# The third tile between an expert's two FFN products is turned one weight unit earlier

## The diff under test

In each expert TensorE turns block 2 after unit 28 instead of after unit 29, and does unit 29, the last of block 1's down part, behind the transposes; the next expert's rows are turned behind unit 29, as before. Unit 29 reads places 6 and 7 of the split tile, block 2 is 6 places wide and writes places 0 to 5. On ScalarE and VectorE the upper and lower part of the turned tile are written ahead of the parts of unit 31 instead of behind them.

```diff
@@ ScalarE, in the loop over experts
                     silu(e, 2)
+                    split_hi(u0 + 31)
+                    hidden_hi(e, 2, 2)
                     split_hi(u0 + 32)
-                    hidden_hi(e, 2, 2)
                     if e < E - 1:
                         gathered_hi(e + 1)
                     split_hi(u0 + 35)
@@ VectorE, in the loop over experts
                     split_lo(u0 + 28)
                     times_up(e, 2)
+                    split_lo(u0 + 31)
+                    hidden_lo(e, 2, 2)
                     split_lo(u0 + 32)
-                    hidden_lo(e, 2, 2)
                     if e < E - 1:
                         gathered_lo(e + 1)
                     split_lo(u0 + 35)
@@ TensorE
-                def down(e, b):
+                def down(e, b, parts=None):
...
-                    for i in range(WIDTHS[b] // 256):
+                    for i in parts or range(WIDTHS[b] // 256):
...
@@ TensorE, in the loop over experts
                     expand(e, "up", 2)
-                    down(e, 1)
+                    down(e, 1, (0, 1, 2))
                     turn_hidden(e, 2, 2)
+                    down(e, 1, (3,))
                     if e < E - 1:
                         turn_rows(e + 1)
                     down(e, 2)
```

## What the kernel has to compute

```python
def swiglu(h, w_gate, w_up, w_down):
    return (jax.nn.silu(h @ w_gate) * (h @ w_up)) @ w_down

def moe_swiglu(h, router, w_gate, w_up, w_down):
    logits = (h @ router).astype(jnp.float32)
    top_v, top_i = lax.top_k(logits, TOP_K)
    probs = jax.nn.softmax(top_v, axis=-1)
    combine = jnp.sum(jax.nn.one_hot(top_i, N_EXPERTS, dtype=jnp.float32) * probs[..., None], axis=-2)
    out = jnp.zeros_like(h)
    for e in range(N_EXPERTS):
        out = out + combine[..., e:e + 1] * swiglu(h, w_gate[e], w_up[e], w_down[e])
    return out
```

## Baseline

| | |
|---|---|
| median of 3 runs | 1445.84 us (1444.29 to 1447.48) |
| the profiled execution's own time | 1444.62 us |
| its span in the profile | 1442.9 us |
| TensorE busy (matmuls) | 1398.5 us, 97% |
| VectorE busy | 1151.0 us, 80% |
| ScalarE busy | 888.9 us, 62% |
| stretch 700 to 1380 us, experts: TensorE, VectorE, ScalarE busy | 677.20, 619.07, 511.76 us of 680 |
| same stretch: granted TensorE clock, DMA | 1.00 of full, 360 GB/s |
| TensorE's only waits from 640 to 1400 us | on `expert_hiddenT_lo` (L1540), 4.1 us, 8 times, longest 1.3 us |
| SyncE's DMA issues, 700 to 1380 us, wait for | TensorE's use of a unit, 457.5 us, 230 times |
| ScalarE's waits from 700 to 1400 us | on TensorE alone; for `split_hi` 129.8 us, 165 times |

### One profiled run, no edit

How to read it: one execution, slowest core, us unless ns; L and a number is a source line. 1 busy time by engine, 2 the same in 40 slices (tenths; PEclk the granted TensorE clock), 3 DMA queues, 4 the chain that set the end, 5 groups by cost and what they waited for, 6 DMA issues and landing times.

```text
span 1442.9 us, 18660 instructions
## 1 busy us (share of the span) xinstructions
PE 1398.5 (97%) x7233; PEld 1185.7 (82%) x7233; DVE 1151.0 (80%) x1448; ACT 888.9 (62%) x1099; POOL 59.7 (4%) x89
## 2 busy tenths in 40 slices
PE   8999999999899999999999999999999999999986
PEld 7997778887799987888888888888888888888875
DVE  6666746645786578799999998998989989989886
ACT  6344434434544445477777777777777777777763
POOL 2200300000041000010000000000000000000000
PEclk9999999999999999999999999999999999999999
DMA  9844875555343224679999999999999999999931
GB/s 353 263 149 156 251 260 189 190 178 185 133 146 106 100 88 138 264 287 405 372 355 375 358 352 377 348 360 357 361 367 358 353 376 351 345 377 359 363 124 44
DMA packets 142426, 392.20 MB, mean 272 GB/s; under 512 B 13217, under 2 KB 40289, under 8 KB 142081
## 3 DMA queue, kind: packets, MB, share of 16 engines
q1 hardware_dynamic: 138096, 377.01, 72.0%
q0 software_dynamic: 3504, 12.13, 2.6%
q10 hardware_dynamic: 736, 1.84, 0.4%
HBM read 383.60 MB, written 7.34 MB: 271 GB/s over the span
## 4 chain that ended last, share of the span: by engine, by line
PE 90%; DVE 7%; ACT 2%; issue 1%; DMA 0%; DVEq 0%; ACTq 0%
PE bank L1637 27%; PE bank L1638 27%; PE bank L1639 27%; DVE weights_lo L1026 2%; PE bank L2121 1%; PE bank L1904 1%; PE bank L1979 1%; DVE hT_lo L1087 1%; PE bank L1891 1%; PE bank L1790 0%; PE bank L1894 0%; PE bank L2080 0%; PE bank L2081 0%; PE bank L1670 0%; DVE expert_hiddenT_lo L1540 0%
## 5 line engine op out<-in xcount | busy, mean ns | idle before, releaser
L1026 DVE TENSOR_TENSOR weights_lo<-raw_weights,weights_hi 128x1024 fp32r<-128x1024 f32 x708 | 828.0, 1224 | 96.7 <-ACT weights_hi L677 94.5
L677 ACT CAST weights_hi<-raw_weights 128x1024 fp32r<-128x1024 f32 x708 | 705.4, 1054 | 209.2 <-PE bank L1639 201.3
L1637 PE MATMUL bank<-weights_hi,gathered_hi 128*128 128x512 f32 (+1 forms) x784 | 290.2, 370 | 0.3 <-DVE weights_lo L1026 0.3
L1638 PE MATMUL bank<-weights_hi,gathered_lo 128*128 128x512 f32 (+1 forms) x784 | 288.9, 368 | 0.0
L1639 PE MATMUL bank<-weights_lo,gathered_hi 128*128 128x512 f32 (+1 forms) x784 | 288.4, 368 | 0.0
L1637 PEld LDWEIGHTS bank<-weights_hi,gathered_hi 128*128 128x128 f32 x784 | 147.7, 188 | 26.2 <-DVE weights_lo L1026 1.0
L1639 PEld LDWEIGHTS bank<-weights_lo,gathered_hi 128*128 128x128 f32 x784 | 147.5, 188 | 25.2
L1638 PEld LDWEIGHTS bank<-weights_hi,gathered_lo 128*128 128x128 f32 x784 | 147.7, 188 | 24.8
L1637 PE MATMUL bank<-weights_hi,expert_hiddenT_hi 128*128 128x512 f32 x352 | 140.6, 399 | 4.1 <-DVE expert_hiddenT_lo L1540 4.1
L1638 PE MATMUL bank<-weights_hi,expert_hiddenT_lo 128*128 128x512 f32 x352 | 139.2, 395 | 0.0
L1639 PE MATMUL bank<-weights_lo,expert_hiddenT_hi 128*128 128x512 f32 x352 | 139.1, 395 | 0.0
(11 more groups left out here) (309 smaller groups left out, 1610.9 us busy)
## 6 DMA issues: line engine op xcount, KB each, us to landing
raw_weights<-in_fe_w_down SPq DMA_DIRECT2D x176, 512.0 KB, 5.1
raw_weights<-in_fe_w_gate SPq DMA_DIRECT2D x128, 512.0 KB, 5.0
raw_weights<-in_fe_w_up SPq DMA_DIRECT2D x128, 512.0 KB, 4.8
raw_weights<-in_fe_w_gate SPq DMA_DIRECT2D x48, 384.0 KB, 4.0
raw_weights<-in_fe_w_up SPq DMA_DIRECT2D x48, 384.0 KB, 4.1
raw_weights<-in_ga_w_in SPq DMA_DIRECT2D x32, 512.0 KB, 10.7
raw_weights<-in_mb_w_in SPq DMA_DIRECT2D x32, 512.0 KB, 4.3
raw_weights<-in_fd_w_gate SPq DMA_DIRECT2D x22, 512.0 KB, 3.9
```

The costliest lines, as they stand in the source:

```text
L677: a.copy(whi[:, u % HIS, half], raw[:, slot_of(u), half]).then_inc(hi_ready, 1)
L1026: d.tensor_tensor(wlo[:, slot_of(u), half], raw[:, slot_of(u), half], whi[:, u % HIS, half].bitcast(F32), ALU.subtract).then_inc(lo_ready, 1)
L1637: m.matmul(o, sh, mh, start=start, stop=False, **kw)
L1638: m.matmul(o, sl, mh, start=False, stop=False, **kw)
```

## Timing with the edit

Run time stayed within half a per cent, down by 0.35%.

| | before | after |
|---|---|---|
| median of 16 runs each | 1446.13 us (1443.69 to 1448.06) | 1441.3 us (1439.47 to 1442.92) |
| ratio, with its 95% interval | | 0.9965 (0.9958 to 0.9971) |
| profiled execution: time, span | 1444.62, 1442.9 us | 1441.97, 1440.2 us |
| TensorE, VectorE, ScalarE busy | 1398.5, 1151.0, 888.9 us | 1399.4, 1151.4, 889.2 us |

The change saves 0.35%, 4.2 to 6.1 us by the interval. The work is the same; a wait is gone.

A forecast was written before the change was run, and what follows sets the result against it. The prediction took TensorE to bound the kernel where the change acts; 4.6 us (seven seams) + 1.4 (last expert) - 0.6 (products broken off) = 5.4 us saved, giving 1440.5 us, range 1438.6 to 1443.4.

The forecast's parts named there:

- nothing lost elsewhere: For the whole kernel: no work is added and nothing should take the 5.4 us back.
- TensorE bounds the stretch: In the experts' stretch TensorE is busy nearly throughout; its only waits are eight for the third turned tile's lower part.
- The loss at a seam: Between the tile's transposes and their first reader, 0.65 us lost at each of seven seams, 4.6 us in all.
- a forecast 1.4: In the last expert six transposes take 2.09 us until the product, against 0.65 us unhindered: 1.4 us lost.
- The price of breaking off the products for transposes once more: In seven experts the first product behind transposes takes 0.08 us longer, costing 0.6 us in all.
- Nothing takes it back on VectorE: The third down part's second unit: its lower parts, now behind the tile's, end some 2.4 us ahead of use.
- The prediction's strongest rival: Tile's lower part made first makes TensorE wait about 1.0 us at eight seams: 8 us lost, time 1448.5 us.

## Looking back

### Why the prediction was right, and which term was off

A seam is where TensorE goes from the second block's down part to the third block's in one expert. The prediction said 1440.5 us, 5.4 us less than the 1445.84 us known then: waits removed at eight seams, less a small price for the new order, and nothing lost elsewhere. Measured were 1441.3 us, ratio 0.9965 with an interval of 0.9958 to 0.9971.

**The main cause.** In each expert TensorE turned the third hidden tile and then, with at most the next expert's eight transposes in between, wanted its lower part, which had still to pass through ScalarE and VectorE: 2.09 us from the first transpose to the product. With the last unit of the second down part moved in between, the lower part was ready 1.95 us before the unit that uses it, the eight marked waits, 4.1 us in all, vanished, and the stretch from the first to the last product that reads a hidden tile fell from 733.8 to 727.7 us. When the next expert's transposes were instead put in front of the tile's, so that nothing covered the way, the same instructions took 7.2 us more than the kernel before (ratio 1.005), 6.2 us of it in that stretch.

**TensorE bounds the stretch, and the waits for the tile's lower part are its only ones there.** This held. The new order on ScalarE and VectorE alone gave 1.0003 (0.9991 to 1.0015) and left the 4.1 us of waits and the stretch of 733.8 us.

**The loss at a seam, read from the distance of starts and not from the marked idle time.** This held. 0.65 us per seam for a marked 0.40 was forecast; the seam, from the start of the last unit or of the tile's transposes, whichever is first, to the unit that reads the tile, fell from 4.88 to 4.23 us. With the change in the first seven experts alone the stretch won 4.5 us, with the last alone 1.5 us, for a forecast 1.4.

**The price of breaking off the products for transposes once more, 0.08 us in each of seven experts, 0.6 us in all: this term was wrong.** The first product behind transposes is indeed 0.08 us longer, but the transposes in front of it are 0.08 us shorter (0.57 us for six in front of a product, 0.65 us in front of other transposes). With both groups of transposes side by side again, ahead of the last unit, the stretch was 727.8 us in one execution, against 727.7. Without the term the prediction's sum is 4.6 + 1.4 = 6.0 us; the stretch shows 6.1.

**Nothing takes it back on VectorE.** This held: the parts of the second unit of the third down part, now made behind the tile's, ended 2.3 us before their use, for a forecast 2.4. The prediction's strongest rival, that the tile's parts made ahead of that unit's would let TensorE wait about 1 us at each seam, did not come true: no such wait is in the trace. The order of the parts is worth something only along with TensorE's: with TensorE's order alone a seam took 4.45 us and the last expert waited 0.83 us, the ratio was 0.9984 (0.9972 to 0.9997) and the stretch won 3.6 us, because the tile's parts stood in line behind those of a unit that was not wanted yet. The Trainium skill, page "TensorE: Matmul & The Clock Gate", section "Architectural detail: the array is 16× 32×32, not 1× 128×128", calls the queues of ScalarE and VectorE strict first in, first out; the traces agree: with the parts' order alone changed, ScalarE stood idle 3.98 us for the tile's transposes and VectorE 3.15 us for its upper part, and the parts of the unit placed behind them came only afterwards.

**From the stretch to the whole time.** That nothing would be lost elsewhere was not borne out in the profiled pair, and the prediction did not reckon with the clock outside the experts. The stretch won 6.1 us there; the medians differ by 4.8 us, and the ratio's interval reaches from 4.2 to 6.1 us. In the profiled pair the rest of the program took back 3.4 us: 1.9 us ahead of the stretch, where the profile of after has a granted clock of 0.73 in 610 to 625 us against 0.89, and 1.5 us behind it, where the clock stood at 1.2 instead of 2.4 GHz for some 7 us. That the change caused the part ahead is not shown: the work there is the same in all eight kernels profiled, and the clock in 600 to 640 us was 0.96 in two (the kernel before, and the one with the parts' order alone changed) and 0.87 in six, the slow one with the rows in front among them. The two levels are in the traces (1.00 and 0.50). The same page of the Trainium skill, section "Part 1: The HAM clock gate", names them as 2.4 and 1.2 GHz and says that how many matmuls run at the lower one at a kernel's start varies from run to run; no trace here repeats a kernel to show that. Whether the half clock behind the experts comes more often with the change was not shown: of six more traces it was there in two and not in four, and the kernel that turned early in the last expert alone kept the full clock. So it is in part luck that the predicted 5.4 us lie so near to the measured 4.8: a term of 0.6 us that did not exist stood where about 1 us was lost outside the stretch, in the profiled pair to the clock; for the sixteen executions of each kernel the cause is not shown.

### What to carry to other kernels

Where an in-order engine makes something that comes back to it through other engines, put work that doesn't need it in between, and move the others' part of the way forward as well, ahead of what is wanted later; check that what is overwritten is not still read (here places 6 and 7 of a tile whose places 0 to 5 were refilled). Size such a wait by the distance of starts against the same pair of instructions elsewhere without a wait, since marked idle time showed 0.40 of 0.65 us, and in the kernel with TensorE's order alone changed none of 0.22 us. Read a gain of a few tenths of a per cent from a fixed pair of instructions around the change, since the rest of the program moved by 3.4 us between two profiles.

### What the runs showed of the hardware

- Transposes and products don't pay for being mixed: 8 transposes take 0.88 us in front of other transposes and 0.79 us in front of a product that is then 0.08 us longer.
- After an idle time of 2.22 us (2.30 in one kernel) and a few products behind the last expert TensorE's clock fell to half in three of eight traces of kernels that do the same work there and stayed full in five; sixteen transposes took 3.68 us at half and 1.97 us at full.
- Executions of the kernel before on one chip ran from 1441.81 us at a mean granted clock of 0.995 to 1448.96 us at 0.987, a wider spread than the gain of the change. Allowing for the clock by the slope among the executions of the kernel before on each of two chips, about 0.7 us for each 0.001, brought five kernels' gains and losses to within 0.4 us of what the profiled stretch shows.
